# Two transformer blocks in fp32 on one core: POOL splits each weight unit in four half-unit instructions in place of two whole ones

### Which function is being tuned?

```python
def first_block(x, ...):
    for l in range(DEPTH):                      # DEPTH = 2, D_FF = 2816
        x = x + 0.5 * swiglu(rmsnorm(x, ffn1_norm[l]), ffn1_w_gate[l], ffn1_w_up[l], ffn1_w_down[l])
        h = rmsnorm(x, mix_norm[l])
        proj = h @ w_in[l]                      # pooled values, q, k, v
        ...                                     # multiscale pooling, rope, dilated attention
        x = x + mixed @ w_out[l]
        x = x + 0.5 * swiglu(rmsnorm(x, ffn2_norm[l]), ffn2_w_gate[l], ffn2_w_up[l], ffn2_w_down[l])
    return rmsnorm(x, final_norm)

def second_block(x, ...):
    h = rmsnorm_2(x, norm_mix_w[l])
    z = h @ w_in[l]
    ...                                         # gated MLP group and sparse attention group
    x = x + mix @ w_o[l]
    h = rmsnorm_2(x, norm_ffn_w[l])
    x = x + (jax.nn.silu(h @ w_gate[l]) * (h @ w_up[l])) @ w_down[l]
    return rmsnorm_2(x, final_norm_w)
```

### What does the change do?

Each of POOL's two instructions per unit (the rounding copy to `wh`, the subtraction to `wl`) now covers 4 of the 8 blocks and is issued twice. The four run in the order high half 0, high half 1, low half 0, low half 1, and POOL waits on a semaphore for each before it issues the next. One more empty instruction (`nop`) that raises a semaphore follows the first half. TensorE and SyncE still wait for `split_done`, which now comes with the second low half.

```diff
@@ semaphores @@
         hi_split = sem("hi_split")
+        lo_half = sem("lo_half")
         split_done = sem("split_done")
@@ split_units, POOL @@
                         pool.wait_ge(unit_used, u + 1)
                         nc.gpsimd.nop().then_inc(split_begun, 1)
                         src = raw[:, e, h, :].rearrange("p (k n) -> p k n", k=8)
-                        nc.gpsimd.tensor_scalar(wh[:, h, :, :], src, 1.0, 1.0, ALU.mult, ALU.mult)\
-                            .then_inc(hi_split, 1)
-                        pool.wait_ge(hi_split, u + 1)
-                        nc.gpsimd.tensor_tensor(wl[:, h, :, :], src, wh[:, h, :, :].bitcast(F32),
+                        for half in range(2):
+                            k = slice(4 * half, 4 * half + 4)
+                            nc.gpsimd.tensor_scalar(wh[:, h, k, :], src[:, k, :], 1.0, 1.0, ALU.mult, ALU.mult)\
+                                .then_inc(hi_split, 1)
+                            pool.wait_ge(hi_split, i * 8 + (4 * e + 2 * h + half + 1))
+                            if half == 0:
+                                nc.gpsimd.nop().then_inc(split_begun, 1)
+                        nc.gpsimd.tensor_tensor(wl[:, h, 0:4, :], src[:, 0:4, :], wh[:, h, 0:4, :].bitcast(F32),
+                                                ALU.subtract).then_inc(lo_half, 1)
+                        pool.wait_ge(lo_half, u + 1)
+                        nc.gpsimd.tensor_tensor(wl[:, h, 4:8, :], src[:, 4:8, :], wh[:, h, 4:8, :].bitcast(F32),
                                                 ALU.subtract).then_inc(split_done, 1)
                         beside(2 * e + h, u)
```

### What did one profiled run look like?

How to read it: one execution, slowest core, us unless ns; L and a number is a source line. 1 busy time by engine, 2 the same in 40 slices (tenths; PEclk the granted TensorE clock), 3 DMA queues, 4 the chain that set the end, 5 groups by cost and what they waited for, 6 DMA issues and landing times.

```text
span 2614.8 us, 31990 instructions
## 1 busy us (share of the span) xinstructions
PE 2546.0 (97%) x11908; PEld 2061.9 (79%) x11908; DVE 1323.9 (51%) x1543; ACT 570.5 (22%) x1028; POOL 1515.9 (58%) x854
## 2 busy tenths in 40 slices
PE   8999999999999999999999999999999988999997
PEld 6888887778888888888877778888886776788886
DVE  5555437656555225554256665555244555655512
ACT  2110014552111011110015641111113454211000
POOL 5666665526666666666665446666662222666664
PEclk9999999999999999999999999999999998999998
DMA  4222222112222222222221112322232110222222
GB/s 152 96 96 97 98 95 81 49 39 91 97 96 97 98 95 96 96 96 97 97 97 65 49 59 88 119 97 97 95 127 81 36 47 33 82 97 95 97 98 79
DMA packets 34664, 228.64 MB, mean 87 GB/s; under 512 B 5269, under 2 KB 6165, under 8 KB 7957
## 3 DMA queue, kind: packets, MB, share of 16 engines
q1 hardware_dynamic: 33140, 225.91, 24.2%
q10 hardware_dynamic: 1440, 1.55, 0.2%
HBM read 225.35 MB, written 2.10 MB: 87 GB/s over the span
## 4 chain that ended last, share of the span: by engine, by line
PE 91%; DVE 5%; ACT 1%; issue 1%; POOL 1%; DMA 0%; SPq 0%; DVEq 0%; POOLq 0%; ACTq 0%
PE bank L562 27%; PE bank L563 27%; PE bank L564 27%; PE bank L691 2%; PE bank L676 1%; PE bank L660 1%; PE bank L583 1%; PE bank L661 1%; PE bank L917 1%; PE bank L902 1%; POOL wl L533 1%; DVE rstd L1422 1%; PE bank L577 1%; PE bank L806 1%; DVE ropet L1506 1%
## 5 line engine op out<-in xcount | busy, mean ns | idle before, releaser
L533 POOL TENSOR_TENSOR wl<-raw,wh 128x1024 fp32r<-128x1024 f32 x412 | 1035.5, 2513 | 34.4
L530 POOL TENSOR_SCALAR wh<-raw 128x1024 fp32r<-128x1024 f32 x412 | 445.2, 1081 | 1038.5 <-PE bank L564 989.0
L562 PE MATMUL bank<-xh,wh 128*128 128x512 f32 x2096 | 819.1, 391 | 0.0
L563 PE MATMUL bank<-xl,wh 128*128 128x512 f32 x2096 | 817.3, 390 | 0.0
L564 PE MATMUL bank<-xh,wl 128*128 128x512 f32 x2096 | 817.2, 390 | 0.0
L564 PEld LDWEIGHTS bank<-xh,wl 128*128 128x128 f32 x2096 | 393.9, 188 | 83.0
L562 PEld LDWEIGHTS bank<-xh,wh 128*128 128x128 f32 x2096 | 394.0, 188 | 81.3
L563 PEld LDWEIGHTS bank<-xl,wh 128*128 128x128 f32 x2096 | 394.0, 188 | 80.9
L562 PE MATMUL bank<-acth,wh 128*128 128x512 f32 x880 | 342.3, 389 | 0.0
L563 PE MATMUL bank<-actl,wh 128*128 128x512 f32 x880 | 342.3, 389 | 0.0
L564 PE MATMUL bank<-acth,wl 128*128 128x512 f32 x880 | 342.3, 389 | 0.0
(11 more groups left out here) (241 smaller groups left out, 2382.6 us busy)
## 6 DMA issues: line engine op xcount, KB each, us to landing
raw<-in_stream SPq DMA_DIRECT2D x206, 1024.0 KB, 4.8
x<-in_x SPq DMA_DIRECT2D x4, 512.0 KB, 7.4
w<-in_w1k SPq DMA_DIRECT2D x1, 2048.0 KB, 10.8
w<-in_w1v SPq DMA_DIRECT2D x1, 2048.0 KB, 8.7
out_dram<-x SPq DMA_DIRECT2D x4, 512.0 KB, 2.7
invcount<-in_c_invcount ACTq DMA_DIRECT2D x1, 512.0 KB, 4.3
wst<-in_ws SPq DMA_DIRECT2D x1, 512.0 KB
band<-in_c_band ACTq DMA_DIRECT2D x1, 448.0 KB, 3.6
```

What stands on the lines that cost most here:

```text
L530: nc.gpsimd.tensor_scalar(wh[:, h, :, :], src, 1.0, 1.0, ALU.mult, ALU.mult)\
L533: nc.gpsimd.tensor_tensor(wl[:, h, :, :], src, wh[:, h, :, :].bitcast(F32), ALU.subtract).then_inc(split_done, 1)
L562: mm = nc.tensor.matmul(bank, wh[:, slot, k, :], rh, start=start, stop=False)
L563: mm = nc.tensor.matmul(bank, wh[:, slot, k, :], rl, start=False, stop=False)
```

### What were the times without the change?

| | before |
|---|---|
| time, median of 3 | 2618.8 us (2615.16 to 2621.03) |
| profiled execution: own time, span | 2616.66 us, 2614.8 us |
| TensorE matmul busy | 2546.0 us (97%) |
| TensorE weight load busy | 2061.9 us (79%) |
| VectorE busy | 1323.9 us (51%) |
| POOL busy | 1515.9 us (58%), 854 instructions |
| ScalarE busy | 570.5 us (22%) |
| chain that ended last | PE 91%, DVE 5%, ACT 1%, POOL 1%, issue 1% |
| granted TensorE clock, mean | 0.992 of full speed |

### What was expected?

TensorE was taken to set the end, with POOL on the path only at stage starts. 2618.8 + 2.8 (seven starts) - 4 (two first mixers) = 2617.6, rounded to 2617.5 us; range 2610 to 2624.

### Did it help?

New time over old: 1.007, so slower.

The changed kernel takes 2637.3 us (median; 2636.5 to 2637.4) against 2619.8 us before (2615.2 to 2621.0), measured together: 17.6 us slower, a ratio of 1.007 with a 95% interval of 1.0058 to 1.0082. The forecast was 2617.5 us.

What follows compares the result with a forecast made beforehand.

Steps and rivals of the forecast that it cites:

- Two more instructions cost nothing in the feed-forward: Feed-forward units: POOL works 1.05 + 2.40 us, then waits 1.91 us for TensorE, so two more instructions there cost nothing.
- the price of the change: POOL's split where TensorE starts a stage: two gaps, two fixed costs and a semaphore step end it 0.4 us later.
- Two terms of that price: In POOL's split: estimated fixed costs of 0.1 us per further instruction, and 0.05 us for the second semaphore step.
- VectorE is let in between the halves: Subtraction halves of 1.2 us let VectorE's two-operand SBUF instructions each go about 1.2 us sooner, if let in.
- its case for slower: VectorE not let in, POOL instructions 0.5 us more each: 7 x 1.4 = 9.8 us later, 2628 us; slower chance 0.15.
- The stage starts: Where TensorE starts a stage, POOL is on the path: split ends 0.4 us later, 7 times, +2.8 us.
- VectorE's gain in the first mixers: Two first mixers: L1493 and kl lie on the chain; 2 us back per layer, -4 us.
- the gating's own time saves nothing: Feed-forward gating on VectorE: the 110 of L1465 (2.88 us) have slack behind them and save nothing.

### Why was the prediction wrong?

The forecast was no change, 2617.5 us; the kernel became 17.6 us slower. The main cause: beside VectorE's gating the split of a unit on POOL grew from 3.85 to 5.03 us. With 0.36 us from the release to the start of the split and 0.06 us from its end to the next matmul, that fills the 5.44 us that TensorE spends on a unit, so TensorE lost 0.13 us on nearly every pair of units. Over the five gate/up loops the traces show 14.5 us. With the gating fed from PSUM, so that VectorE and POOL no longer hold each other up there, the changed kernel took 2624.7 us against 2619.1 us for the kernel before beside it. So about 12 of the 17.6 us are this. The rest lies, by the trace, in the starts of stages, where VectorE runs the norm's instructions and the split also takes 5.02 us in place of 3.84; no run took that part away by itself.

**"Two more instructions cost nothing in the feed-forward" failed, and decided the outcome.** It compared a split of 1.05 + 2.40 us with the wait of 1.91 us behind it, both from the down projection, where VectorE is idle. In the gate/up loop every second unit runs beside three VectorE instructions with two SBUF inputs. The trace of before showed that unit too, with 2.71 us for the subtraction and 1.59 us of wait. Not all of such a wait is slack: in the changed kernel, where TensorE already loses time, POOL still waits 0.41 us behind the long split, which is hand-over. Without it 1.18 us of slack were left before, and the change took all of it. And the price of the change was put at 0.4 us: it is 0.64 us undisturbed (two high halves of 0.62 with 0.19 us between, two low halves of 1.29, gaps of 0.08: 4.18 us for 3.54) and 1.18 us beside VectorE. Two terms of that price, 0.1 us for each further instruction and 0.05 us for a semaphore step, came from no row. The runs showed 0.19 us for a further copy, 0.18 us for a further subtraction, and a gap of 0.19 us between the two high halves.

**That VectorE is let in between the halves was right, and its price was left out.** The forecast booked only VectorE's gain; its case for slower was that VectorE is not let in. It was the other way round. (The sum for that case, 2618.8 + 9.8, is 2628.6 us and not 2628.) Each engine runs one whole instruction while the other waits: with whole units VectorE slipped in once (POOL 0.31 us late) and then waited out 2.4 us of subtraction, with half units it slips in three times and POOL is 0.21, 0.31 and 0.33 us late. The Trainium skill, page "SBUF — State Buffer", section "Who interferes with whom", says that a VectorE instruction with two SBUF inputs contends with a GpSimd instruction that reads SBUF, and its section on the two separate sides calls the shared ports an exclusive lock for a whole instruction. The traces agree: with one input from PSUM the gating took 0.68 to 0.69 us and POOL's half subtraction 1.29 us, with both from SBUF up to 1.58 and 1.62 us.

**The further instructions alone do not make the split too long; the turns on top of them do.** Of the 1.18 us beside VectorE 0.64 are instructions and gaps and 0.54 are turns. Without the turns, with the gating fed from PSUM, the split is 4.18 us and a pair of units takes 10.88 us as before. A memset that lengthened the split of the kernel before to 4.44 us without further reads of SBUF left the time at 2620.5 us (before 2619.1). The changed kernel without the waits inside its halves had shorter gaps, and its split was still 5.03 us beside VectorE, with 2634.5 us. And each half of the change alone stays under the threshold, which lies between 4.44 and 5.03 us: 4.43 us with only the high part halved (2617.4 us), 4.44 us with only the low part halved (2616.2 us), against 2618.4 us for the kernel before beside them.

**The stage starts were right in kind, too small in size.** The forecast put 0.4 us on each of seven, 2.8 us. At six starts TensorE waited 1.65 us for POOL in place of 0.47, 1.18 us more each, and all waits of this kind grew from 12.5 to 22.1 us.

**VectorE's gain in the first mixers was there, smaller than forecast, and eaten by the stage starts.** The instruction that writes sinr fell from 2.90 to 1.78 us, the two that write kl from 4.27 to 2.01 us together, and TensorE no longer waited for kl. But their neighbours became longer: cosr grew from 0.69 to 1.02 us, the two of qs from 1.40 to 2.39 us, so that VectorE was done with kl 1.8 us sooner. The forecast was 2 us back per mixer. The stretch from norm to norm became only 0.08 and 0.13 us shorter, though it also holds a stage start that waits 1.18 us longer; by that sum, an estimate, a mixer won about 1.3 us.

**That the gating's own time saves nothing was right.** VectorE's busy time fell by 196 us with no gain, and in the kernel before with the gating fed from PSUM the time stayed (2620.2 for 2619.1 us).

### What carries over to other kernels?

Slack of a producer is to be read at its most disturbed unit, not at a clean one, and compared as a whole path (release, production, hand-over) with the consumer's period: here a split of 4.44 us cost nothing and one of 5.03 us cost 0.13 us on nearly every pair, because 5.03 us with 0.42 us of hand-over fills the consumer's 5.44 us. Read the trace for it in the distance of a repeated instruction (10.88 against 11.01 us), as the busy share does not show it. Where two engines take turns on a shared resource by whole instructions, cutting one engine's work into pieces gives the other more turns; that can help if the other engine is the late one (the first mixers here, about 1.3 us each by estimate) and hurts if the one that is cut has little slack. In the gate/up loop VectorE had slack and POOL too little, and one cut of the two would have been free (2617.4 and 2616.2 us, against 2618.4 us).

### What did the runs show of the hardware?

- Two POOL halves cost more than the whole: the copy 2 x 0.62 us for 1.05, the subtraction 2 x 1.29 for 2.40. Between two high halves with a wait and an empty instruction lay 0.19 us, between the others 0.08 us.
- The turns fill what the gaps leave: without the waits between its halves POOL took 1.21 us for the two copies when undisturbed, in place of 0.62 + 0.19 + 0.62, and its whole split was the same 5.03 us beside VectorE.
- A weight that comes exactly when TensorE wants it is already late: the matmuls behind it started 0.33, 0.24 and 0.23 us apart for 0.227, and the profile counts that time as busy (210.0 of 210.0 us from 40 to 250 us, with 917 matmuls in place of 928).
